# Layer norm split between GpSimd and VectorE pairs, and a four-tile start of the pointwise product behind it

## The edit

GpSimd centres tiles 4 to 7 and divides none; VectorE centres tiles 0 to 3 and divides all eight, mostly in pairs, in an order woven with the splits. GpSimd has one more unit of weights to split, and does all of them before the mean. Pw2 begins with four tiles instead of two, and its row work has a fixed order, in which a residual no longer waits for its own completion.

```diff
-POOL_UNITS = range(AHEAD, AHEAD + KT)
+POOL_UNITS = range(AHEAD, AHEAD + KT + 1)
+        def normed(m):
+            return m + 1 if m < 2 else 2 + m // 2
 # ScalarE
             even_columns(KT - 2)
+            split_hi(POOL_UNITS[-1])
             shifted_square(KT - 2)
...
-                if m % 2 == 0:
-                    act.wait_ge(s_nv, m // 2 + 1)
-                else:
-                    act.wait_ge(s_np, m // 2 + 1)
+                act.wait_ge(s_nv, normed(m))
...
-            for i in range(KT // 2):
-                split_hi(U_PW2 + i + AHEAD)
-                for m in (2 * i, 2 * i + 1):
-                    next_h(1, m, m, C0)
+            for m in range(KT):
+                if m == 0:
+                    split_hi(U_PW2 + 1 + AHEAD)
+                if m == 4:
+                    split_hi(U_PW2 + 2 + AHEAD)
+                if m == 7:
+                    split_hi(U_PW2 + 3 + AHEAD)
+                next_h(1, m, m, C0)
 # VectorE: residual() with a bias returns without waiting for itself
-            def centre(m):
-                v.tensor_tensor(CONV[:, m, :], CONV[:, m, :], MU[:, :], ALU.subtract).then_inc(s_centred, 1)
-            def divide(m):
-                dve.wait_ge(s_centred, m // 2 + 1)
-                v.tensor_tensor(CONV[:, m, :], CONV[:, m, :], RSTD[:, :], ALU.mult).then_inc(s_nv, 1)
-            centre(0)
-            centre(2)
+            def centre(i):
+                pair = CONV[:, 2 * i:2 * i + 2, :]
+                v.tensor_tensor(pair, pair, MU[:, :].unsqueeze(1).broadcast_to((P, 2, N0)), ALU.subtract).then_inc(s_centred, 1)
+            def divide(i):
+                if i < 2:
+                    dve.wait_ge(s_centred, i + 1)
+                else:
+                    dve.wait_ge(s_pcentred, 2 * i - 2)
+                pair = CONV[:, 2 * i:2 * i + 2, :]
+                v.tensor_tensor(pair, pair, RSTD[:, :].unsqueeze(1).broadcast_to((P, 2, N0)), ALU.mult).then_inc(s_nv, 1)
+            def parts_of(m):   # the body of the old loop: wait for SiLU m, then CH (m >= 4), CL, CB
...
+            centre(0)
             dve.wait_ge(s_root, ROOTS.index("layer norm") + 1)
             v.reciprocal(RSTD[:, :], ROOT[:, 0:N0]).then_inc(s_rstd, 1)
-            divide(0)
-            divide(2)
-            centre(4)
-            centre(6)
-            for m in range(KT):
-                ... CH, CL, CB of tile m ...
-                if m < 2:
-                    divide(4 + 2 * m)
+            dve.wait_ge(s_centred, 1)
+            for m in range(2):
+                v.tensor_tensor(CONV[:, m, :], CONV[:, m, :], RSTD[:, :], ALU.mult).then_inc(s_nv, 1)
+            centre(1)
+            parts_of(0)
+            divide(1)
+            parts_of(1)
+            parts_of(2)
+            divide(2)
+            parts_of(3)
+            parts_of(4)
+            divide(3)
+            for m in range(5, KT):
+                parts_of(m)
-            for i in range(KT // 2):
-                last = i == KT // 2 - 1
-                for m in (2 * i, 2 * i + 1):
-                    if not last:
-                        split_lo(U_PW2 + i + AHEAD, m % 2)
-                    residual(TILE0[U_PW2] + m, m, m, C0, par(PB2 + m))
-                    h_lo(1, m, 2 * KT + m, C0)
-                    h_bf16(m, C0)
-                if last:
-                    split_lo(U_PW2 + i + AHEAD, 0)
-                    split_lo(U_PW2 + i + AHEAD, 1)
+            # take_pw2 is the residual; next_parts is h_lo and h_bf16
+            take_pw2(0); take_pw2(1)
+            split_lo(U_PW2 + 1 + AHEAD, 0); split_lo(U_PW2 + 1 + AHEAD, 1)
+            take_pw2(2); take_pw2(3)
+            for m in range(4):
+                next_parts(m)
+            take_pw2(4)
+            split_lo(U_PW2 + 2 + AHEAD, 0); split_lo(U_PW2 + 2 + AHEAD, 1)
+            next_parts(4)
+            take_pw2(5); next_parts(5)
+            take_pw2(6); split_lo(U_PW2 + 3 + AHEAD, 0); next_parts(6)
+            take_pw2(7); split_lo(U_PW2 + 3 + AHEAD, 1); next_parts(7)
 # GpSimd
-            for u in POOL_UNITS[:-1]:
+            for u in POOL_UNITS:
                 split_lo(u, 0)
                 split_lo(u, 1)
             pool.wait_ge(s_mu, 1)
-            for m in range(1, KT, 2):
+            for m in range(KT // 2, KT):
                 g.tensor_tensor(CONV[:, m, :], CONV[:, m, :], MU[:, :], ALU.subtract).then_inc(s_pcentred, 1)
-            pool.wait_ge(s_rstd, 1)
-            for m in range(1, KT, 2):
-                pool.wait_ge(s_pcentred, m // 2 + 1)
-                g.tensor_tensor(CONV[:, m, :], CONV[:, m, :], RSTD[:, :], ALU.mult).then_inc(s_np, 1)
-            split_lo(POOL_UNITS[-1], 0)
-            split_lo(POOL_UNITS[-1], 1)
             add_squares(2, N0)
 # TensorE
-            split_tiles([(U_PW2, 0, 0), (U_PW2, 1, 0)], CH, CL, CB, c_ready)
-            for m in range(2, KT):
+            split_tiles([(U_PW2 + i // 2, i % 2, 0) for i in range(4)], CH, CL, CB, c_ready)
+            for m in range(4, KT):
                 split_tiles([(U_PW2 + m // 2, m % 2, 0)], CH, CL, CB)
```

More of the change, by code:

```diff
@@ L385, in build @@
         s_nv = sem("normed_by_dve")
-        s_np = sem("normed_by_pool")
         s_cs = sem("conv_module_ready")
@@ L785, in residual @@
                     v.scalar_tensor_tensor(x, bank(t, NX - c), bias, x, ALU.add, ALU.add).then_inc(s_res, 1)
+                    return
                 dve.wait_ge(s_res, n + 1)
@@ L874, in _ @@
             v.tensor_tensor(MU2[:, :], PS[:, 5, 0:N0], MU2[:, :], ALU.subtract).then_inc(s_var, 1)
-            def centre(m):
-                v.tensor_tensor(CONV[:, m, :], CONV[:, m, :], MU[:, :], ALU.subtract).then_inc(s_centred, 1)
-            def divide(m):
-                dve.wait_ge(s_centred, m // 2 + 1)
-                v.tensor_tensor(CONV[:, m, :], CONV[:, m, :], RSTD[:, :], ALU.mult).then_inc(s_nv, 1)
-            centre(0)
-            centre(2)
-            dve.wait_ge(s_root, ROOTS.index("layer norm") + 1)
-            v.reciprocal(RSTD[:, :], ROOT[:, 0:N0]).then_inc(s_rstd, 1)
-            dve.wait_ge(s_rstd, 1)
-            divide(0)
-            divide(2)
-            centre(4)
-            centre(6)
-            for m in range(KT):
+            def centre(i):
[9 more added lines that the diff above has]
+            def parts_of(m):
                 dve.wait_ge(s_cs, m + 1)
@@ L897, in _, with take_pw2, next_parts @@
                 v.tensor_copy(CB[:, m, :], CH[:, m, :].bitcast(F32)).then_inc(s_cb, 1)
-                if m < 2:
-                    divide(4 + 2 * m)
-            for i in range(KT // 2):
-                last = i == KT // 2 - 1
-                for m in (2 * i, 2 * i + 1):
-                    if not last:
-                        split_lo(U_PW2 + i + AHEAD, m % 2)
-                    residual(TILE0[U_PW2] + m, m, m, C0, par(PB2 + m))
-                    h_lo(1, m, 2 * KT + m, C0)
-                    h_bf16(m, C0)
-                if last:
-                    split_lo(U_PW2 + i + AHEAD, 0)
-                    split_lo(U_PW2 + i + AHEAD, 1)
+            centre(0)
+            dve.wait_ge(s_root, ROOTS.index("layer norm") + 1)
+            v.reciprocal(RSTD[:, :], ROOT[:, 0:N0]).then_inc(s_rstd, 1)
+            dve.wait_ge(s_rstd, 1)
+            dve.wait_ge(s_centred, 1)
[12 more added lines that the diff above has]
+                parts_of(m)
+            def take_pw2(m):
+                residual(TILE0[U_PW2] + m, m, m, C0, par(PB2 + m))
+            def next_parts(m):
+                h_lo(1, m, 2 * KT + m, C0)
+                h_bf16(m, C0)
+            take_pw2(0)
+            take_pw2(1)
+            split_lo(U_PW2 + 1 + AHEAD, 0)
+            split_lo(U_PW2 + 1 + AHEAD, 1)
+            take_pw2(2)
+            take_pw2(3)
+            for m in range(4):
+                next_parts(m)
+            take_pw2(4)
+            split_lo(U_PW2 + 2 + AHEAD, 0)
+            split_lo(U_PW2 + 2 + AHEAD, 1)
+            next_parts(4)
+            take_pw2(5)
+            next_parts(5)
+            take_pw2(6)
+            split_lo(U_PW2 + 3 + AHEAD, 0)
+            next_parts(6)
+            take_pw2(7)
+            split_lo(U_PW2 + 3 + AHEAD, 1)
+            next_parts(7)
             def gate(l, f, n, G):
```

## What the kernel has to compute

```python
def _layernorm(x, g, b):
    mu = jnp.mean(xf, axis=-1, keepdims=True)
    var = jnp.mean(jnp.square(xf - mu), axis=-1, keepdims=True)
    y = (xf - mu) * lax.rsqrt(var + EPS)
    return y * g + b

def _conv_module(h, hist, w_pw1, b_pw1, w_dw, b_dw, ln_g, ln_b, w_pw2, b_pw2):
    a = h @ w_pw1 + b_pw1
    glu = a[..., :D_MODEL] * jax.nn.sigmoid(a[..., D_MODEL:])
    full = jnp.concatenate([hist, glu], axis=1)
    c = jax.nn.silu(_layernorm(_causal_dwconv(full, w_dw, b_dw), ln_g, ln_b))
    return c @ w_pw2 + b_pw2, full[:, -(CONV_WIDTH - 1):]

# layer 0:
x = x + out
h = _rmsnorm(x, norm_ffn[0])
# then a gated feed-forward net with a causal convolution of width 3 on its gate
```

## The kernel as it stood

| | |
|---|---|
| time, median of 3 runs | 564.47 us (563.79 to 565.49) |
| time of the profiled execution | 563.27 us |
| its span, the slowest core | 561.5 us (the cores: 559.3 to 561.5) |
| busy share: TensorE, VectorE, ScalarE, GpSimd | 95%, 63%, 54%, 37% |
| weight splits to LO on VectorE (97) and on GpSimd (22) | 130.0 us and 58.1 us |
| chain that ended last | TensorE 76%, VectorE 11%, DMA, GpSimd and ScalarE 3% each |

### Profiler output for the unedited kernel

How to read it: one execution, slowest core, us unless ns; L and a number is a source line. 1 busy time by engine, 2 the same in 40 slices (tenths; PEclk the granted TensorE clock), 3 DMA queues, 4 the chain that set the end, 5 groups by cost and what they waited for, 6 DMA issues and landing times.

```text
span 561.5 us, 11651 instructions; the slowest of 8 cores (559.3 to 561.5 us)
## 1 busy us (share of the span) xinstructions
PE 531.1 (95%) x4418; PEld 496.8 (88%) x4418; DVE 355.0 (63%) x722; ACT 300.9 (54%) x615; POOL 209.1 (37%) x271
## 2 busy tenths in 40 slices
PE   6899999999599999999999999999999999999884
PEld 3799999998498899999999999999878999999883
DVE  2783322222977887767777386545874888888653
ACT  4532222222455787676767354350485876777662
POOL 2163333300702365444445011122231345444695
PEclk8799999999789999999999999999999999999998
DMA  8987776676036655455476544247640999999941
GB/s 194 308 278 226 237 221 211 214 220 208 13 137 107 213 220 204 179 179 198 164 266 236 207 160 171 76 109 252 176 89 2 296 322 333 337 324 309 340 154 39
DMA packets 20464, 114.08 MB, mean 203 GB/s; under 512 B 4434, under 2 KB 6994, under 8 KB 7994
## 3 DMA queue, kind: packets, MB, share of 16 engines
q1 hardware_dynamic: 20410, 113.35, 62.3%
HBM read 111.89 MB, written 1.46 MB: 202 GB/s over the span
## 4 chain that ended last, share of the span: by engine, by line
PE 76%; DVE 11%; DMA 3%; issue 3%; POOL 3%; ACT 3%; SPq 0%; DVEq 0%; ACTq 0%; POOLq 0%
PE PS L1289 15%; PE PS L1290 15%; PE PS L1297 14%; PE PS L1363 10%; PE PS L1328 6%; PE PS L1308 3%; PE PS L1476 2%; DVE LO L758 2%; POOL LO L1168 2%; DMA RAW<-in_w_dn 2%; PE PS L1313 2%; PE PS L1346 2%; PE PS L1562 2%; DMA X<-in_x 2%; ACT HI L530 1%
## 5 line engine op out<-in xcount | busy, mean ns | idle before, releaser
L758 DVE TENSOR_TENSOR LO<-RAW,HI 128x1024 bf16<-128x1024 f32 (+1 forms) x97 | 130.0, 1351 | 20.3 <-ACT HI L530 20.0
L530 ACT ACTIVATE HI<-RAW 128x1024 fp32r<-128x1024 f32 (+1 forms) x117 | 129.7, 1130 | 15.3 <-PE PS L1297 11.8
L1289 PE MATMUL PS<-HP,HI 128*128 128x262 f32 (+2 forms) x504 | 135.6, 301 | 0.0
L1290 PE MATMUL PS<-HP,HI 128*128 128x262 f32 (+2 forms) x504 | 129.2, 288 | 0.0
L1289 PEld LDWEIGHTS PS<-HP,HI 128*128 128x128 f32 x504 | 95.5, 190 | 1.2
L1290 PEld LDWEIGHTS PS<-HP,HI 128*128 128x128 f32 x504 | 95.2, 189 | 0.3
L1168 POOL TENSOR_TENSOR LO<-RAW,HI 128x1024 bf16<-128x1024 f32 (+1 forms) x22 | 58.1, 2655 | 59.2 <-ACT HI L530 59.2
L1297 PE MATMUL PS<-HB,LO 128*128 128x262 bf16 (+2 forms) x504 | 68.9, 280 | 0.0
L1202 POOL TENSOR_TENSOR SL<-SL,RS 128x262 f32<-128x262 f32 (+1 forms) x44 | 42.0, 955 | 48.6 <-ACT SL L645 48.6
L1363 PE MATMUL PS<-XP,TAPS 128*128 128x130 f32 x512 | 58.6, 275 | 0.4 <-DVE XP L820 0.4
L1363 PEld LDWEIGHTS PS<-XP,TAPS 128*128 128x128 f32 x512 | 58.0, 190 | 1.0 <-DVE XP L820 0.7
(11 more groups left out here) (186 smaller groups left out, 968.1 us busy)
## 6 DMA issues: line engine op xcount, KB each, us to landing
RAW<-in_w_in SPq DMA_DIRECT2D x39, 1024.0 KB, 6.5
RAW<-in_w_dn SPq DMA_DIRECT2D x15, 1408.0 KB, 8.8
TAPS<-in_w_taps SPq DMA_DIRECT2D x16, 1024.0 KB, 7.1
RAW<-in_w_pw SPq DMA_DIRECT2D x11, 1024.0 KB, 10.6
XRAW<-in_w_in SPq DMA_DIRECT2D x5, 1024.0 KB, 7.5
RAW<-in_w_q SPq DMA_DIRECT2D x4, 1024.0 KB, 7.1
RAW<-in_w_o SPq DMA_DIRECT2D x3, 1024.0 KB, 5.9
RAW<-in_w_kv SPq DMA_DIRECT2D x2, 1024.0 KB, 6.4
```

What stands on the lines that cost most here:

```text
L530: F_(HI[:, u % PARTS, lo:hi], raw_unit(u)[:, lo:hi], ACT.Copy).then_inc(s_hi, 1)
L758: v.tensor_tensor(LO[:, u % PARTS, lo:hi], raw_unit(u)[:, lo:hi], HI[:, u % PARTS, lo:hi].bitcast(F32), ALU.subtract).then_inc(s_lo, 1)
L1289: mm(out, HI[:, u % PARTS, w], hi[:, k, c:], start=k == 0, stop=False)
L1290: mm(out, HI[:, u % PARTS, w], lo[:, k, c:], start=False, stop=False)
```

## Timing with the edit

The kernel now needs 0.79% less time.

The changed kernel took 559.16 us (median of 4; 558.41 to 560.31), the kernel before 564.13 us (median of 4): ratio 0.9921, 95% interval 0.9894 to 0.9948, about 4.5 us faster (5.0 by the medians).

The account below looks back on a forecast made before the run. After the layer norm mean everything waits for VectorE, then pw2's row work sets the pace. A saving of 7.7 us less 1.5 held back was taken as 6.3: 564.5 - 6.3 = 558.2 us, range 555.0 to 561.3.

Parts of the forecast that it names:

- Pw2 begins near 145.5 us, the first tile is done near 156: After the layer norm mean: pw2 begins near 145.5 us, first tile done near 156 against 160.00 us, 4 us.
- The row work shrinks from 23.4 to 19.5 us because residuals taken ahead hide most of 5.2 us of waits: VectorE's row stage of the eight pw2 tiles: 23.4 us becomes about 19.5, ending near 175.7 us.
- 1.5 us held back for GpSimd's square sums and a disturbed convolution: Taken off the 7.7 us saved, for square sums stretching VectorE's casts and added splits disturbing the convolution.
- Behind the row work TensorE is dense, so the shift reaches the end: After pw2's row work: TensorE is dense, so the kernel ends 6.3 us sooner, at 558.2 us.
- The other side: half clock through all of pw2, 571 us: In pw2: sparse feeding keeps TensorE at half clock through eight tiles, kernel about 571 us; given little, slower overall 0.03.
- The gross saving: Up to the end of pw2's row stage: 7.7 us saved, before 1.5 us is held back.
- the net one: Over the whole kernel: 6.3 us saved after the amount held back, 564.5 to 558.2 us.

## Looking back

### Why the prediction of 558.2 us held, and which of its steps did not

The main cause of the faster time is the place of one weight split on GpSimd. In the kernel before, two halves of about 2.4 us each ran beside VectorE's layer norm work, and a cast and a divide that need 0.28 and 0.42 us took 2.43 and 2.58. Moving only that split ahead of the mean, with nothing else of the change, gave a ratio of 0.9929, against 0.9921 for the whole change; putting a split back behind the mean in the changed kernel gave 0.9992. The kernel before, VectorE's cast and GpSimd's two halves:

```profile
146.98 2.43 DVE L897 CAST CB<-CH 128x264 bf16<-128x264 f32 x1
146.73 4.89 POOL L1168 TENSOR_TENSOR LO<-RAW,HI 128x1024 bf16<-128x1024 f32 x2
```

The cast and the divide lost 4.3 us together, and with the split moved the last of pw2's parts came 4.2 us earlier (14.8 us after the mean instead of 19.0). The Trainium skill, "SBUF — State Buffer", section "SBUF: two separate sides", describes an exclusive lock on a port pair that VectorE and GpSimd share: of a GpSimd operation that reads SBUF and a VectorE operation with two inputs there, whichever starts first has the pair for its whole instruction, and the other is blocked. The divide has two such inputs and started 0.12 us behind the second half; its 2.58 us beside 2.40 agree.

**Pw2 begins near 145.5 us, the first tile is done near 156.** Right: 145.53 us, and the first residual at 155.83. Counted from the mean the residual came after 16.6 us instead of 20.9 to 21.4, 4.3 to 4.8 us earlier; the forecast had 4 us. But moving the split alone brought it as far; the paired divides and the start with four tiles together added nothing to it.

**The row work shrinks from 23.4 to 19.5 us because residuals taken ahead hide most of 5.2 us of waits.** Mis-sized: it measured 20.9 us. VectorE's waits in it, as its timeline lists them, fell from 5.5 to 3.5 us only. The order by itself was worth 1.5 us (with the old order in the changed kernel the last copy came 39.1 us after the mean, against 37.6). Hiding waits for single tiles made a new wait: VectorE stood 1.85 us for ScalarE's rounding of the next unit's weights, and one pair of splits took 2.90 us, where the pair before it took 2.36 us.

**1.5 us held back for GpSimd's square sums and a disturbed convolution.** The convolution lost nothing: the mean came at 136.9 to 139.2 us on the eight cores, at 137.1 to 139.0 before. Nor did the square sums cost more than before: of the row work's eight bf16 copies two took 0.75 and 0.85 us, where six had taken 0.75 to 0.86 and the others 0.29. The allowance was for the wrong thing. (7.7 less 1.5 is 6.2, not the 6.3 that was subtracted.)

**Behind the row work TensorE is dense, so the shift reaches the end.** This step failed. The quicker pw2 left TensorE waiting 1.84 and then up to 0.97 us for the last two tiles' operands, and on six of eight cores the granted clock fell behind these waits to its lower level, 1.2 of 2.4 GHz. Take as a mark the start of the LO products of the feed-forward net's second unit, from which every kernel needs the same 372 to 374 us to the end. On the two cores that kept their clock it came 42.4 us after the mean; on the others 43.2 to 45.4. With products that nobody reads placed in those waits all cores kept full clock, all stood at 42.4 to 42.5 us, and the ratio was 0.9880 instead of 0.9921, about 2.3 us of time, with intervals that just touch. So of some 7 us saved (49.5 to 42.4) up to 3 us were given back on the slowest cores. Set against the early split alone (44.9 to 45.0 us on every core, at full clock), the rest of the change gained 2.5 us where the clock held and nothing on its slowest cores. The Trainium skill, "TensorE: Matmul & The Clock Gate", Part 1 (The HAM clock gate), has the lower level as the default, which activity lifts. The traces agree, with 0.50 granted after 4.93 us of idling in the kernel before, and 1.00 on all cores from 140 to 190 us with the waits filled; but two cores kept 1.00 through the same unfilled waits.

**The other side: half clock through all of pw2, 571 us.** It didn't come: 1.00 was granted from 140 to 160 us on all cores. The risk was real, at another place, and with a start of two tiles instead of four two cores fell here too (mean 0.83 and 0.91).

The gross saving was forecast as 7.7 us and was about 7.0 on cores with full clock; the net one was forecast as 6.3 us and measured 4.5 to 5.0. That the predicted time came out within 1 us is in part luck: the 1.5 us held back for two other reasons covered the shortfall of the row work and part of the clock's price.

### What to carry to other kernels

Look for a long GpSimd operation beside short VectorE ones on the critical chain, and move it to where VectorE waits anyway: here one such move alone was worth as much as the whole change (ratio 0.9929 against 0.9921). When a change makes TensorE arrive earlier at a wait, read the granted clock behind that wait on every core, since the slowest one sets the time. A few products that nobody reads, sized to the wait, tell at once whether the clock is the price.

### What the runs showed that was not expected

The same program with nearly the same waits keeps its clock on some cores and loses it on others: in the changed kernel the delay of the second unit ranged from none (two cores) over 0.7 to 0.9 us (two) to 2.6 to 3.0 us (four). No run shows what decides between the cores, but in the profiled executions longer waits cost it on more of them: 0.74 and 0.58 us in the kernel before on none, 1.84 and 0.97 in the changed kernel on six, 1.8 and 1.75 with the old row order on all eight. The loss spread the cores' spans from 551.9 to 557.5 us, where before they were 559.3 to 561.5. The four-tile start, taken for part of the gain, had no measurable share: with two tiles the ratio was 0.9911.
